# Four result buffers instead of two in the final norm of an encoder layer

### What does this kernel compute?

```python
def rmsnorm(x, g):
    x32 = x.astype(jnp.float32)
    y = x32 * lax.rsqrt(jnp.mean(x32 * x32, axis=-1, keepdims=True) + RMS_EPS)
    return (y * g.astype(jnp.float32)).astype(x.dtype)

def encoder_trunk(x, ...):
    for l in range(DEPTH):            # DEPTH = 1
        ...
        x = x + jnp.concatenate([y_pool, y_lru, y_conv], axis=-1) @ w_out[l]
        x = x + expert_choice_ffn(rmsnorm(x, norm2_g[l]), ...)
    return rmsnorm(x, final_g)
```

### What does the change do?

The result tile `fin_y` has four buffers and not two, with a semaphore for each. Tile t uses buffer t mod 4, and VectorE waits for the store of tile t-4 and not for that of tile t-2. The other lines, loads, order of issue and arithmetic stay.

```diff
-        fin_y = s6.take("fin_y", [P, 2, D], F32)
+        fin_y = s6.take("fin_y", [P, 4, D], F32)
...
-        f_st = [sem_of(f"f_st{p}") for p in range(2)]
+        f_st = [sem_of(f"f_st{p}") for p in range(4)]
...
                 for q in range(4):
-                    f_store(4 * i + q, q % 2)
+                    f_store(4 * i + q, q)
                     f_load(4 * i + q + 4, q)
             for t in range(NT - 6, NT - 4):
-                f_store(t, t % 2)
+                f_store(t, t % 4)
                 f_load(t + 4, t % 4)
             for t in range(NT - 4, NT):
-                f_store(t, t % 2)
+                f_store(t, t % 4)
+            for p in range(4):
+                e.wait_ge(f_st[p], 16 * len(range(p, NT, 4)))
             for p in range(2):
-                e.wait_ge(f_st[p], 16 * NT // 2)
                 e.wait_ge(resid_st[p], 16 * NT // 2)
...
             def f_tile(t, q, k):
-                p, before = q % 2, 2 * k + q // 2
+                p, before = q, k
                 e.wait_ge(f_sd, t + 1)
```

### What did one profiled run look like?

How to read it: one execution, slowest core, us unless ns; L and a number is a source line. 1 busy time by engine, 2 the same in 40 slices (tenths; PEclk the granted TensorE clock), 3 DMA queues, 4 the chain that set the end, 5 groups by cost and what they waited for, 6 DMA issues and landing times.

```text
span 2781.3 us, 43046 instructions
## 1 busy us (share of the span) xinstructions
PE 2524.1 (91%) x15942; PEld 2212.6 (80%) x15942; DVE 1734.8 (62%) x2055; ACT 1135.9 (41%) x1552; POOL 500.9 (18%) x349
## 2 busy tenths in 40 slices
PE   6999899989699369999999999999999999999980
PEld 4454355557478269999999999999999999999980
DVE  4499756687245755666666666566567567557534
ACT  4101555552023134544544444444454454454423
POOL 0000022230000011321321321321321312312210
PEclk9999999999899579999999999999999999999995
DMA  5000011135666146866866767767767767668638
GB/s 173 16 16 15 34 51 34 34 119 178 192 234 220 33 127 184 212 165 185 210 166 182 194 169 202 188 172 201 187 169 207 190 159 218 181 162 219 170 77 280
DMA packets 647622, 425.67 MB, mean 153 GB/s; under 512 B 28992, under 2 KB 622144, under 8 KB 646464
## 3 DMA queue, kind: packets, MB, share of 16 engines
q1 hardware_dynamic: 619840, 385.84, 47.2%
q0 software_dynamic: 27648, 37.77, 7.0%
HBM read 357.48 MB, written 66.06 MB: 152 GB/s over the span
## 4 chain that ended last, share of the span: by engine, by line
PE 77%; DVE 11%; DMA 4%; issue 3%; ACT 2%; SPq 1%; POOL 0%; ACTq 0%; DVEq 0%; POOLq 0%
PE ps L1234 40%; PE ps L1251 20%; PE ps L1032 8%; DVE rows L1343 6%; PE ps L1123 3%; DMA resid<-e_x 1%; PE ps L986 1%; DMA y<-fin_y 1%; PE ps L1140 1%; PE ps L1020 1%; PE ps L1007 1%; DMA e_in<-mixed 1%; DVE over_t L1590 1%; ACT rows L841 1%; SPq L582 1%
## 5 line engine op out<-in xcount | busy, mean ns | idle before, releaser
L1234 PE MATMUL ps<-x_h,w_l 128*128 128x288 f32 x2816 | 831.3, 295 | 24.7 <-issue 24.6
L1234 PE MATMUL ps<-x_l,w_h 128*128 128x288 f32 x2816 | 829.9, 295 | 4.0 <-issue 3.9
L1234 PE MATMUL ps<-x_h,w_h 128*128 128x288 f32 x2816 | 829.5, 295 | 2.1 <-issue 2.0
L1621 DVE TENSOR_TENSOR w_l<-raw,w_h 128x1024 fp32r<-128x1024 f32 (+1 forms) x480 | 637.1, 1328 | 266.7 <-ACT w_h L922 259.5
L922 ACT ACTIVATE w_h<-raw 128x1024 fp32r<-128x1024 f32 (+1 forms) x480 | 544.0, 1143 | 428.4 <-PE ps L1251 272.4
L1234 PEld LDWEIGHTS ps<-x_h,w_l 128*128 128x128 f32 x2816 | 529.9, 188 | 25.7 <-issue 25.4
L1234 PEld LDWEIGHTS ps<-x_l,w_h 128*128 128x128 f32 x2816 | 530.0, 188 | 6.1 <-issue 6.1
L1234 PEld LDWEIGHTS ps<-x_h,w_h 128*128 128x128 f32 x2816 | 530.0, 188 | 3.3 <-issue 3.3
L691 POOL DMA_INDIRECT resid<-y_rows,idx_cur x144 | 250.2, 1737 | 983.0 <-ACT y_rows L937 948.5
L1251 PE MATMUL ps<-h_h,w_h 128*128 128x288 f32 x1408 | 413.9, 294 | 0.0
L1251 PE MATMUL ps<-h_h,w_l 128*128 128x288 f32 x1408 | 413.9, 294 | 0.0
(11 more groups left out here) (219 smaller groups left out, 2469.7 us busy)
## 6 DMA issues: line engine op xcount, KB each, us to landing
raw<-w_gate SPq DMA_DIRECT2D x176, 512.0 KB
raw<-w_up SPq DMA_DIRECT2D x176, 512.0 KB
raw<-w_down SPq DMA_DIRECT2D x128, 704.0 KB
n_x<-x SPq DMA_DIRECT2D x18, 512.0 KB, 4.2
e_x<-x SPq DMA_DIRECT2D x18, 512.0 KB, 3.8
resid<-e_x SPq DMA_DIRECT2D x18, 512.0 KB, 4.3
s_x<-resid SPq DMA_DIRECT2D x18, 512.0 KB, 4.4
resid<-s_r SPq DMA_DIRECT2D x18, 512.0 KB, 3.1
```

The costliest lines, as they stand in the source:

```text
L1234: ins = e.matmul(ps[:, bank, 0:SLOTS], lhs(k), rhs[:, k, 0:SLOTS], start=m == 1, stop=m == 3 * KD)
L1621: e.tensor_tensor(w_l[:, m % SPLIT, 0:k * P], raw[:, m % RAW, 0:k * P], w_h[:, m % SPLIT, 0:k * P].bitcast(F32), ALU.subtract).then_inc(lo ...
```

### How long did it take before?

| what | before |
|---|---|
| median of 3 runs | 2764.83 us (2763.77 to 2765.41) |
| the profiled execution's own time | 2783.07 us |
| its span | 2781.3 us |
| first load of the final norm issued | 2720.00 us |
| last of its VectorE work ends | about 2778 us |
| TensorE busy over the span | 2524.1 us (91%) |
| VectorE waiting for stores of `fin_y` | 20.2 us in 15 waits |
| ScalarE waiting for loads of `fin_x`, the first included | 44.9 us in 15 waits |
| load of a tile, issue to landing, median | 5.1 us |
| store of a tile, issue to landing, median | 4.2 us |

### What did the forecast say?

The prediction took the transfers, at about 352 GB/s, to bound the final norm; 2 us of recovered idle time and 1 us at the end made a 3 us gain, forecasting 2761.8 us, range 2758.8 to 2764.6.

### Faster or slower?

About level: a run takes 0.33% less time than it did.

The changed kernel took 2754.86 us (median of 7 runs, 2754.31 to 2758.22), against 2763.77 us (7 runs) before: a ratio of 0.9967, 95% interval 0.9957 to 0.9977, so 8.9 us less by the medians. The profiled execution took 2755.5 us, with a span of 2753.7 us. The profiled execution of before had lost some 19 us ahead of the norm, in work that the change does not touch (its first load of the norm went out at 2720.00 us, this one's at 2700.53), so the two spans are not to be set against each other. The norm by itself is: from its first load to the end it took 61.3 us before and takes 53.2 us now, 8.1 us less. These are one execution of each kernel; the 0.8 us between 8.1 and 8.9 is less than the runs of either kernel differ among themselves.

What follows compares the result with a forecast made beforehand.

Steps and rivals of the forecast that it cites:

- The transfers are nearly the bound already: Final norm, 2736 to 2774 us: transfers at 334 to 354 GB/s are near the limit, about 3 us a tile at 352.
- the idle share of 3.2 us: Final norm: the transfer engines' idle time, 1.7 us in the first stretch, then 0.1, 0.5, 0.3 and 0.6, is the gain.
- VectorE's own work is no bound: Final norm: VectorE works 1.67 us a tile, against about 3 us that the tile's 1.05 MB needs in transfers.
- Four buffers remove VectorE's wait for stores: Final norm: the wait, 2.26 us for the last tile but one, goes almost wholly; the transfers it hid remain.
- The first stretch fills sooner: Start of the norm: the third tile needs no wait, the queue fills at once; 2 us taken of 3.2 us idle.
- the last tile starts up to 1.6 us sooner: End of the norm: the tile before is done early, so VectorE's last starts sooner; 1 us taken, as part overlaps idle time.
- The way to the other side: loads queue behind more stores: SyncE queue: two more stores before the last load, 1.5 us each, end 3 us later, about 2768 us; slower by over 0.2%: 0.03.

### Why was the prediction wrong?

The main cause of the measured outcome: before the change each result buffer's round trip, VectorE's tile of 1.67 us and a store's landing of about 4.2 us, let only two tiles pass in 6.1 us. With four buffers VectorE waits for no store, more transfers are in flight, and the rate in the middle of the norm goes from 334 to 354 GB/s up to 413 to 420. With all four buffers in place but VectorE made to wait for the store two tiles back again, the kernel took 2764.46 us, 1.0001 of the time before; with the wait four back it took 2754.86 us.

The prediction forecast 2761.8 us, a gain of 3 us; the gain was 8.9 us by the medians.

- *The transfers are nearly the bound already, as the transfer engines are busy 0.93 to 0.99 of the time.* This is the step that failed. It took 352 GB/s for what full engines move, about 3 us for a tile's 1.05 MB, and the idle share of 3.2 us for all that could be won. After the change the same engines move 413 to 420 GB/s at a share of 1.02 to 1.03, and a tile takes 2.49 us. From the third tile's start on VectorE to the seventeenth's it took 43.3 us before and 35.9 us now: 7.4 of the norm's 8.1 us come from the middle, where the prediction counted 1.5 us of idle time behind the first stretch. The share does not give the room: where VectorE was made to wait for the store of the tile just before, 210 GB/s showed as 0.61. The trace of before held two signs of this. In the norm 354 GB/s stood beside a share of 0.93 and 352 beside 0.99, and near its start, from 7 to 17 us, the kernel moved 372 GB/s at a share of 1.08. That was the most in any 10 us of that trace, so the 420 could not be read from it. The higher rate was seen only by pushing for it: with eight load buffers the rate stayed at 419 GB/s while a load's landing rose from 5.8 to 8.9 us. The Trainium skill, "Perfetto Trace Analysis", section "Identifying the Most-Contended Engine", says that the occupancy of the 16 DMA engines misleads and that the throughput, as a share of the peak, is to be read instead; on the occupancy these rows agree, 352 GB/s at 0.99 and 419 at 1.03. The Trainium skill, "HBM Reference", section "Specifications (TRN2)", puts a core that streams alone at about 425 GB/s; the 419 to 420 of these runs is near it. By that page's figure the 352 of before is five sixths of what such a core moves, an estimate.
- *VectorE's own work is no bound.* Right: 1.67 us a tile, below the 2.49 us at which tiles now pass.
- *Four buffers remove VectorE's wait for stores.* Right: 20.2 us of waits went to none. But the wait was read as hidden under full transfers, while it was what kept them from being full. The chain of waits of before gave half of its last 66 us to those stores (49.9%), in rounds of 6.1 us for two tiles. A sum over that loop gives 3.0 us a tile, as the 352 GB/s do: the rows of before allowed two readings, and the prediction weighed only one.
- *The first stretch fills sooner, and the last tile starts up to 1.6 us sooner.* The direction was right in both. The third tile starts on VectorE 10.0 us after the first load and not 11.2, 1.2 us won by then, where 2 us were taken for the whole stretch. VectorE's last tile begins 0.2 us after its root is ready and not 1.7; but from the seventeenth tile's start to the end it took 6.8 us before and 7.2 us now, so the 1 us taken for the end is not to be found as a term of its own. These were small terms beside the one that was missing.
- *The way to the other side: loads queue behind more stores.* They do, a load's median landing rose from 5.1 to 5.8 us and a store's from 4.2 to 5.2, but tiles passed faster all the same, every 2.49 us and not every 3.10.

### What carries over to other kernels?

When a loop of buffers waits on a transfer, add up the loop (the engine's tile, the issue, the landing) and divide by the buffers in it: if that gives the measured pace, the loop can be the bound, whatever the transfer engines' busy share says. The sum alone does not prove it, because a landing grows when transfers queue. Before the change the stores over two buffers came to 3.0 us a tile, and with the wait three tiles back instead of two the rate rose from 346 to 419 GB/s: that loop was the bound. After the change the loads over four buffers came to 2.5 us a tile, the pace again, but with eight buffers the rate stayed at 419 GB/s and the landing grew: that loop alone was not. So widen the loop and watch whether the rate or the landing rises, and read the rate in GB/s, not the distance of the share from 1.

Here three result buffers were enough. A store's landing of 5.2 us with VectorE's 1.9 us (a tile and the time to the issue), over three tiles, is 2.4 us, just under the 2.49 us at which tiles pass, and with the wait three tiles back VectorE waited for no store.

### What did the runs show of the hardware?

The DMA share is no measure of the rate: 210 GB/s at 0.61, 346 at 0.97, 419 at 1.03, all for the same tiles of 0.52 MB in and out on one queue. These pairs give the busy time that stands behind each 4096 bytes, the size of a packet here: about 190, 184 and 161 ns, an estimate. Why a packet counts as longer where fewer transfers are in flight is not shown. A transfer's landing depends on how much is in flight: at the median a store took 2.9 us where VectorE waited for the store just before, 3.9 where it waited two back, 5.2 three or four back, and 8.1 with eight load buffers, where the rate had stopped rising. The medians of a load and a store, over the time of a tile, give how many transfers of 0.52 MB are in flight, an estimate: about 1.4 where the rate was 210 GB/s, 3.0 at 346, 4.4 at 419, and 6.8 with eight load buffers, still at 419. Half of the highest rate comes with a single tile in the loop of stores; the last sixth (346 to 419 GB/s) takes more transfers in flight, and the share hardly moves over it.
